# A fused two-block network kernel: branch weights split one filler ahead, four score banks, fillers in two halves inside the heads' outputs, forget gates projected first

## The edit

- A filler's branch weights are split (high part on ScalarE, low part on VectorE) at the end of the filler before; the first filler of each group has its split at a place of its own.
- Attention scores rotate through banks 0, 1, 2 and 4 instead of 0, 1 and 2. The transposes use banks 5 and 0 instead of 4 and 5, so before the second transpose TensorE waits for the exponentials that free bank 0.
- In `outputs`, the filler that followed a head is issued inside it: four of its eight gate steps after the second transpose, the other four after the fourth, its branch product at the end.
- The recurrence's units are projected in the order forget gates, output gates, then q and i; the first level's arguments and exponentials come before the first filler. That filler lies around the transposes of the values, and the second one moves from ahead of the recurrence into level 2.

```diff
@@ -397,6 +397,8 @@
 
+        SCORES, TURNS = (bank[0], bank[1], bank[2], bank[4]), (bank[5], bank[0])
+
         def token_rows(first, t):
@@ -790,7 +792,6 @@
                 nc.scalar.preload_act_table_set("exp_and_others")
-                branch_high(f)
                 act.wait_ge(unit_done, n.unit + rel + 1)
@@ -798,6 +799,8 @@
                 convert(rel + 2)
+                if f + 1 not in FIRST_FILLS:
+                    branch_high(f + 1)
 
@@ -834,7 +837,7 @@
                             act.wait_ge(nmax_ready, n.block + e + 1)
-                            nc.scalar.activation(at_["p"](h, a)[:, b * S:(b + 1) * S], bank[e % 3][:], ACT.Exp,
+                            nc.scalar.activation(at_["p"](h, a)[:, b * S:(b + 1) * S], SCORES[e % 4][:], ACT.Exp,
                                                  bias=nmax[:, col:col + 1],
@@ -844,7 +847,7 @@
                             act.wait_ge(head_done, n.head + h)
-                        nc.scalar.activation(at_["pt"](kc)[:], bank[4 + t % 2][:], ACT.Copy).then_inc(pt_ready[0], 1)
+                        nc.scalar.activation(at_["pt"](kc)[:], TURNS[t % 2][:], ACT.Copy).then_inc(pt_ready[0], 1)
                     if h % 2:
@@ -1090,6 +1093,7 @@
                 project("mla", 4, wk(4), 32)
+                branch_high(MLA_FILL)
                 roots(mla_norms(l))
@@ -1108,6 +1112,7 @@
                     project("diff", c, wk(c))
+                branch_high(DIFF_FILL)
                 parts([token_rows(DIFF_V, t) for t in range(TB)])
@@ -1121,17 +1126,17 @@
                 n.zbase = n.z
-                for c in range(6):
-                    project("hgrn", c, wk(c), func=ACT.Copy if c < 4 else ACT.Sigmoid)
-                parts([token_rows(H_V, t) for t in range(TB)])
-                for c in range(6, 10):
+                for c in H_ORDER[:6]:
                     project("hgrn", c, wk(c), func=ACT.Sigmoid)
...
                 nc.scalar.activation(wk(H_F, 4), wk(H_F, 4), ACT.Ln).then_inc(lnf_ready, 1)
+                for c in H_ORDER[6:]:
+                    project("hgrn", c, wk(c))
+                branch_high(H_FILL)
+                level_exps(2 * l, 0)
+                parts([token_rows(H_V, t) for t in range(TB)])
                 fill(H_FILL)
-                level_exps(2 * l, 0)
-                fill(H_FILL + 1)
                 recurrence(0, H_FILL_AT[0])
@@ -1364,12 +1369,13 @@
                 g = n.merge + f
-                branch_low(f)
                 dve.wait_ge(sig_ready, g + 1)
...
                 next_weights("gate", f)
+                if f + 1 not in FIRST_FILLS:
+                    branch_low(f + 1)
 
@@ -1396,7 +1402,7 @@
                             dve.wait_ge(score_ready, n.block + e + 1)
-                            nc.vector.tensor_reduce(nmax[:, col:col + 1], bank[e % 3][:], AX.X, ALU.max,
+                            nc.vector.tensor_reduce(nmax[:, col:col + 1], SCORES[e % 4][:], AX.X, ALU.max,
                                                     negate=True).then_inc(nmax_ready, 1)
@@ -1424,7 +1430,7 @@
                             dve.wait_ge(head_done, n.head + h)
-                        nc.vector.tensor_copy(at_["pt"](kc)[:], bank[4 + t % 2][:]).then_inc(pt_ready[1], 1)
+                        nc.vector.tensor_copy(at_["pt"](kc)[:], TURNS[t % 2][:]).then_inc(pt_ready[1], 1)
                     if h % 2:
@@ -1597,15 +1603,12 @@
                             .then_inc(hmerged, 1)
-                if p == 0:
-                    level_args(0, pair, 0)
-                    fill(H_FILL)
                 for lv in range(len(LEVELS)):
...
                     if lv == 0:
-                        fill((H_FILL + 1, H_FILL + 4)[p])
+                        fill((H_FILL, H_FILL + 4)[p])
                     if lv - 2 in fills:
@@ -1640,6 +1643,7 @@
                 ins.then_inc(kr_placed, 1)
+                branch_low(MLA_FILL)
                 normalise([latents, compressed])
@@ -1665,6 +1669,7 @@
                 next_weights("diff", 5)
+                branch_low(DIFF_FILL)
                 n.z += 6 + TB
@@ -1680,9 +1685,9 @@
 
-                for c in range(8):
+                for c in H_ORDER[:4]:
                     next_weights("hgrn", c)
-                n.z += 8 + TB
+                n.z += 4
                 dve.wait_ge(z_ready, n.z)
@@ -1690,10 +1695,15 @@
                 nc.vector.tensor_scalar(wk(H_F, 4), wk(H_F, 4), 2.0 ** -60, None, ALU.max).then_inc(f_ready, 1)
-                next_weights("hgrn", 8)
-                next_weights("hgrn", 9)
-                n.z += 2
+                for c in H_ORDER[4:7]:
+                    next_weights("hgrn", c)
                 dve.wait_ge(lnf_ready, l + 1)
+                level_args(0, 2 * l, 0)
+                for c in H_ORDER[7:]:
+                    next_weights("hgrn", c)
+                branch_low(H_FILL)
+                n.z += 6 + TB
+                dve.wait_ge(z_ready, n.z - TB)
                 recurrence(0, H_FILL_AT[0])
@@ -2053,16 +2063,16 @@
                             e = (h * mp + a) * TB + b
-                            if e >= 3:
-                                pe.wait_ge(exp_ready, n.block + e - 2)
+                            if e >= 4:
+                                pe.wait_ge(exp_ready, n.block + e - 3)
                             q_hi, q_lo = (part[:, b * P:(b + 1) * P] for part in q)
                             k_hi, k_lo = k
-                            dst = bank[e % 3][:]
+                            dst = SCORES[e % 4][:]
                             nc.tensor.matmul(dst, q_hi, k_hi, start=True, stop=False)
...
 
-                def outputs(h):
+                def outputs(h, f):
                     pe.wait_ge(p_scaled, (n.head + h + 1) * TB)
@@ -2071,7 +2081,7 @@
                         for b in range(TB):
-                            ins = nc.tensor.transpose(bank[4 + t % 2][:, b * P:(b + 1) * P],
+                            ins = nc.tensor.transpose(TURNS[t % 2][:, b * P:(b + 1) * P],
                                                       at_["p"](h, 0)[:, b * S + kc * P:b * S + (kc + 1) * P], ident)
@@ -2083,20 +2093,29 @@
                     turn(0)
-                    for kc in range(1, TB):
+                    if h + 1 < len(heads):
+                        pe.wait_ge(exp_ready, n.block + (h + 2) * mp * TB - 3)
+                    turn(1)
+                    if f is not None:
+                        gate(f, 0, 4)
+                    if h == 2:
+                        pe.wait_ge(o_ready, n.opair + 1)
+                    for kc in range(2, TB):
+                        weigh(kc - 2)
                         turn(kc)
-                        if kc == 1 and h == 2:
-                            pe.wait_ge(o_ready, n.opair + 1)
-                        weigh(kc - 1)
+                    if f is not None:
+                        gate(f, 4, DC)
+                    weigh(TB - 2)
                     weigh(TB - 1)
+                    if f is not None:
+                        branch(l, f)
                 scores(0)
...
                 for h in range(len(heads)):
-                    if h + 1 < len(heads):
+                    last = h + 1 == len(heads)
+                    if not last:
                         scores(h + 1)
-                    outputs(h)
-                    if h + 1 < len(heads):
-                        fill(l, fills + h + 1)
+                    outputs(h, None if last else fills + h + 1)
                 n.block += TB * mp * len(heads)
@@ -2264,14 +2283,13 @@
                 n.zbase = n.z
-                for c in range(6):
+                for c in H_ORDER:
                     project("hgrn", c)
-                pe.wait_ge(z_ready, n.z - 2)
+                gate(H_FILL, 0, 4)
+                pe.wait_ge(z_ready, n.z)
                 token_major([wk(H_I), wk(H_I + 1)])
-                for c in range(6, 10):
-                    project("hgrn", c)
-                fill(l, H_FILL)
-                fill(l, H_FILL + 1)
+                gate(H_FILL, 4, DC)
+                branch(l, H_FILL)
                 pe.wait_ge(z_ready, n.z)
@@ -2486,12 +2504,14 @@
 MERGES = len(BRANCHES) * DC
+H_ORDER = (4, 5, 6, 7, 8, 9, 0, 1, 2, 3)
 MIX_UNITS = [("fnet", 0), ("fnet", 1)] + [("mla", c_) for c_ in range(5)] + [("gate", f_) for f_ in range(0, 8)] + \
     [("diff", c_) for c_ in range(6)] + [("gate", f_) for f_ in range(8, 16)] + \
-    [("hgrn", c_) for c_ in range(10)] + [("gate", f_) for f_ in range(16, 32)] + [("out", d_) for d_ in range(DC)]
+    [("hgrn", c_) for c_ in H_ORDER] + [("gate", f_) for f_ in range(16, 32)] + [("out", d_) for d_ in range(DC)]
 MIX_UNIT = {what_: rel_ for rel_, what_ in enumerate(MIX_UNITS)}
 MLA_FILL, DIFF_FILL, H_FILL, H_DENSE = 0, 8, 16, 24
-H_FILL_AT = ({3: 18, 6: 19}, {4: 21})
+FIRST_FILLS = (MLA_FILL, DIFF_FILL, H_FILL, MERGES)
+H_FILL_AT = ({2: 17, 4: 18, 6: 19}, {4: 21})
 UNITS_OF = {"norm": 0, "ffn": 2 * FC + 3 * DC, "pool": 4, "fox": 33, "mix": len(MIX_UNITS)}
```

## The program it belongs to

```python
for l in range(DEPTH):
    h = rmsnorm(x, ln_mix[l])
    z = h @ w_in[l]
    (c_q, c_kv, k_rope, fnet_in, dq, dk, dv,
     hq, hi, hf_fwd, hf_bwd, hg, gate_logits) = split_cols(z, IN_WIDTHS)
    o_mla = mla_mixer(...)      # 4 heads: softmax(q k^T) v
    o_fnet = fnet_mixer(fnet_in)
    o_diff = diff_mixer(...)    # 4 heads: (softmax(q1 k1^T) - lam softmax(q2 k2^T)) v
    o_hgrn = hgrn2_mixer(...)   # two gated recurrences, f = lb + (1 - lb) sigmoid(z)
    merged = jnp.zeros_like(x)
    for n, o_branch in enumerate((o_mla, o_fnet, o_diff, o_hgrn)):
        gate = jax.nn.sigmoid(gate_logits[..., n * D_MODEL:(n + 1) * D_MODEL])
        merged = merged + gate * (o_branch @ w_branch[l, n])
    x = x + merged @ w_out[l]
    ...                         # then a gated feed-forward part
```

## The kernel as it stood

| what | value |
|---|---|
| time, median of 3 runs | 4112.22 us (4111.95 to 4112.43) |
| the profiled execution's own time | 4118.98 us |
| its span in the trace | 4117.2 us |
| mean granted TensorE clock | 0.949 of full speed |
| TensorE matmul busy | 3795.9 us, 92% |
| VectorE busy | 1901.4 us, 46% |
| ScalarE busy | 1441.7 us, 35% |
| chain of waits, TensorE's share | 80% (VectorE 9%, issue 4%, ScalarE 4%) |

### Its profile

One profiled execution on the slowest core, in us unless ns is written; L12 is line 12 of the kernel. 1 busy time (PEld: TensorE's weight loads), 2 busy tenths in 40 slices (PEclk: granted clock), 3 DMA queues, 4 the chain that ended last, 5 costly groups with the idle time before them and its releaser, 6 DMA issues.

```text
span 4117.2 us, 45152 instructions
## 1 busy us (share of the span) xinstructions
PE 3795.9 (92%) x16532; PEld 2966.7 (72%) x16532; DVE 1901.4 (46%) x2651; ACT 1441.7 (35%) x2140; POOL 253.0 (6%) x154
## 2 busy tenths in 40 slices
PE   6999599999999999999988987999998989699999
PEld 5888477878886777887656665788865657577887
DVE  6743666333334554333344456533335353754333
ACT  3222322232224543222434344432234344443221
POOL 1000200000000000000001001200001010120000
PEclk8999799999999999999998888999999989799999
DMA  7843177423332212334112121233331212122332
GB/s 258 257 124 98 62 245 245 123 88 97 97 94 71 57 53 86 96 97 120 48 37 63 34 63 45 81 98 97 94 101 43 55 39 65 33 73 87 96 94 86
DMA packets 639949, 390.86 MB, mean 95 GB/s; under 512 B 17856, under 2 KB 601408, under 8 KB 638656
## 3 DMA queue, kind: packets, MB, share of 16 engines
q1 hardware_dynamic: 634432, 376.82, 31.1%
q10 hardware_dynamic: 5376, 12.14, 0.8%
HBM read 386.81 MB, written 2.10 MB: 94 GB/s over the span
## 4 chain that ended last, share of the span: by engine, by line
PE 80%; DVE 9%; issue 4%; ACT 4%; DMA 2%; POOL 1%; SPq 0%; ACTq 0%; DVEq 0%; POOLq 0%
PE bank L1908 22%; PE bank L1909 21%; PE bank L1910 21%; PE bank L2081 2%; DMA work<-in_ada_w 2%; DVE ada_acc L1225 1%; PE bank L1923 1%; DVE w_lo L1208 1%; PE bank L2023 1%; PE bank L2042 1%; PE bank L1924 1%; PE bank L1925 1%; PE bank L2025 1%; ACT w_hi L709 1%; PE bank L2024 1%
## 5 line engine op out<-in xcount | busy, mean ns | idle before, releaser
L1208 DVE TENSOR_TENSOR w_lo<-stage,w_hi 128x1024 fp32r<-128x1024 f32 x571 | 700.0, 1226 | 1494.5 <-ACT w_hi L709 1494.3
L1908 PE MATMUL bank<-h_hi,w_hi 128*128 128x512 f32 x3064 | 1233.3, 403 | 47.2 <-DVE h_lo L1460 29.9
L1909 PE MATMUL bank<-h_lo,w_hi 128*128 128x512 f32 x3064 | 1210.2, 395 | 0.0
L1910 PE MATMUL bank<-h_hi,w_lo 128*128 128x512 f32 x3064 | 1208.7, 394 | 0.0
L709 ACT ACTIVATE w_hi<-stage 128x1024 fp32r<-128x1024 f32 x571 | 603.6, 1058 | 1265.5 <-PE bank L1910 1176.3
L1908 PEld LDWEIGHTS bank<-h_hi,w_hi 128*128 128x128 f32 x3064 | 586.1, 191 | 199.7 <-issue 36.5
L1909 PEld LDWEIGHTS bank<-h_lo,w_hi 128*128 128x128 f32 x3064 | 586.8, 192 | 128.8 <-issue 7.9
L1910 PEld LDWEIGHTS bank<-h_hi,w_lo 128*128 128x128 f32 x3064 | 585.8, 191 | 125.1
L1910 PE MATMUL bank<-a_hi,w_lo 128*128 128x512 f32 x1056 | 410.8, 389 | 0.0
L1908 PE MATMUL bank<-a_hi,w_hi 128*128 128x512 f32 x1056 | 410.8, 389 | 0.0
L1909 PE MATMUL bank<-a_lo,w_hi 128*128 128x512 f32 x1056 | 410.8, 389 | 0.0
(11 more groups left out here) (262 smaller groups left out, 3792.5 us busy)
## 6 DMA issues: line engine op xcount, KB each, us to landing
stage<-in_ffn_w_in SPq DMA_DIRECT2D x176, 512.0 KB, 3.8
stage<-in_w_in SPq DMA_DIRECT2D x108, 512.0 KB, 3.9
stage<-in_w_gate_up SPq DMA_DIRECT2D x88, 512.0 KB, 3.7
ada_stage<-in_ada_w SPq DMA_DIRECT2D x128, 256.0 KB, 4.6
work<-in_ada_w SPq DMA_DIRECT2D x128, 256.0 KB, 6.1
stage<-in_ffn_w_out SPq DMA_DIRECT2D x64, 512.0 KB, 3.6
stage<-in_w_down SPq DMA_DIRECT2D x32, 512.0 KB, 3.7
stage<-in_ffn_w_out SPq DMA_DIRECT2D x32, 384.0 KB, 3.0
```

Of the source, the lines that this page charges most:

```text
L1208: nc.vector.tensor_tensor(w_lo[:, w * WORDS:(w + 1) * WORDS], stage[:, slot * WORDS:(slot + 1) * WORDS], w_hi[:, w * WORDS:(w + 1) * WORDS ...
L1908: nc.tensor.matmul(dst, wh, chunk(hi, k), start=first and a == 0, stop=False)
L1909: nc.tensor.matmul(dst, wh, chunk(lo, k), start=False, stop=False)
L1910: ins = nc.tensor.matmul(dst, wl, chunk(hi, k), start=False, stop=last and a == len(ks) - 1)
```

## On the chip

New time over old: 0.9869, so faster.

| what | before | changed |
|---|---|---|
| time, median | 4112.09 us (4110.98 to 4112.43) | 4060.48 us (4059.71 to 4066.12) |
| ratio, 95% interval | | 0.9869 (0.9857 to 0.9881) |
| span of the profiled execution | 4117.2 us | 4058.9 us |
| mean granted TensorE clock | 0.949 | 0.954 |
| TensorE matmul busy | 3795.9 us | 3771.5 us, 93% |

The ratio is worth 53.9 us of 4112. The spans of the two profiled executions differ by 58.3 us (that of the kernel before took 4118.98 us by its own time, above the median), and the two mixers' own spans by 27.8 and 30.7 us (659.1 to 631.3 and 663.7 to 633.0), which is all of it. TensorE issues the same 16532 matmuls in 24 us less of busy time; the other 34 us of the 58 are idle time that it no longer has.

A forecast was written before the change was run, and what follows sets the result against it. TensorE was taken to bound the kernel, with waits to cover in two mixers: 14 + 9 + 3 + 3 + 2 = 31 us a mixer, cut to 28, so 56 for both, giving 4056 us (range 4020 to 4092).

The forecast's parts named there:

- Splits ahead at the remaining fillers: At the fillers outside the heads and HGRN terms, splitting branch weights one filler earlier saves 2 us a mixer.
- Four microseconds off each of three diff heads and 2 off the first: Diff heads: the split no longer holds the filler; the 25.7 us period falls to about 21 to 22, saving 14 us.
- The first level's arguments hide under projections: HGRN: with forget gates first, Ln and the first level's arguments run during projections, saving 9 us a mixer.
- a filler at level 2: HGRN recurrence: a filler placed at level 2 covers another 3 us of TensorE's waits a mixer.
- Small waits in the MLA heads: MLA heads: the change covers small waits of TensorE there, saving 3 us a mixer.
- The way to the other side: Late exponentials and softmax weights add 3 us to each of 12 heads: 4130 us; chance of slower 0.10.

## Looking back

### Why the prediction came out right in the sum and wrong in its parts

The forecast was 4056 us, made of 14 us a mixer in the diff heads, 12 in HGRN, 3 in the MLA heads and 2 from the splits elsewhere, cut from 31 to 28 us. The measured 4060.5 us lies in its range, and the traces give 27.8 and 30.7 us for the two mixers. That the sum came out is luck: it hid an error of 20 us a mixer in the diff heads and errors of about the same size the other way, which cancelled it.

**Main cause of the gain.** TensorE no longer waits for the low part of the branch weights: 30.2 us of such waits in the second mixer are gone. Some of it came back, as 5.3 us of waiting for the tanh of the filler before and 5.3 for the roped keys. In the whole span TensorE's idle time fell by 34 us and its matmul time, for the same matmuls, by 24, with the mean granted clock at 0.954 instead of 0.949. With the splits put back to the beginning of each filler, and nothing else, the kernel lost 33 us of its 54, and the wait was back at 42.0 us. The other two parts lost 28 us (both attentions put back) and 21 us (HGRN put back). The three losses sum to 82 us, more than the 54 that the whole change brought: the splits ahead and the new order of the heads need each other. Splits ahead lengthened the old heads from 75.7 to 80.5 us (MLA, 4.2 us of it matmul time at a granted clock of 0.89 instead of 0.95) and from 100.0 to 108.7 us (diff); in the new order they cost nothing (69.6 against 70.5 us with late splits) or up to 2 us (106.6 against 104.5 in the second mixer, 106.5 against 105.8 in the first).

**Splits ahead at the remaining fillers, forecast 2 us.** This is the term that was far too small. By the kernel with the splits put back, they made 9.1 us between the first filler and the MLA heads (69.1 to 60.0) and 7.1 us in HGRN's section (205.3 to 198.2); in the first mixer 5.2 and 8.7 us. Two things were missed. The wait of 30.2 us was spread over eleven places, most of them outside the heads, with single waits of 5.6, 5.0 and 6.9 us; their places, and not their total, would have shown it. The longest single wait was no guide either: the 6.9 us between the MLA heads and the diff heads came back as 5.3 us for the tanh, and that stage gained 1 us by the splits ahead in one mixer and nothing in the other. And the matmuls ran faster: in the stretch between the first filler and the MLA heads of the second mixer the granted clock was 0.91 with the waits and 0.98 without, and the matmuls' own time went from 55.5 to 50.9 us, half of the 9.1. In the first mixer it was 53.9 us, and the gain that much smaller.

**Four microseconds off each of three diff heads and 2 off the first, forecast 14 us.** This step failed; the diff heads got slower, 100.0 to 106.6 us, and all of it is idle time of TensorE. The forecast put TensorE's own work at about 20 us a head and took the wait for the split as what held the loop. But TensorE's matmuls took 93.2 of the 100.0 us before, 23 a head at a granted clock of 0.81, so at that clock covering waits could give 6.8 us in all, and the wait for the split was only 1.3 us of them. A head's round is set by VectorE and ScalarE: softmax weights, the filler's product, the next weight unit's low part, then the maxima and exponentials of the next head. It got longer in two ways.

The larger loss lies in one round, between the third and the fourth filler product of the stage: 25.7 us before, 29.2 in the changed kernel, with a wait of 6.2 us for the exponentials. It belongs to the new order of the heads. With the old order of the diff heads put back and the splits ahead this round was 27.1 us; with the new order kept and the splits put back to the beginning of each filler it was 30.7 us, and the diff heads took 104.5 and 105.8 us in the two mixers, still slower than the 100.0 of before. A part of it is the filler's second half, which delays the last output matmul of the second head and with it VectorE's copy of the outputs and the softmax weights behind it: put behind that matmul, it cut the wait from 6.2 to 3.5 us and the round to 26.4, though no gain in the kernel's time could be resolved.

The other loss is the split ahead, one more step in every round, ahead of the maxima. Alone it takes 0.42 us; there it takes 1.5 us, as GpSimd begins its merge of 2.2 us when the filler's product is ready. With this step moved behind the maxima in the diff heads alone, it took 0.41 us, TensorE's waits in the diff heads fell by 4.3 and 4.7 us in the two mixers, and the heads took 100.1 and 103.8 us. The kernel was 12.7 us faster than the changed one (ratio to before 0.9838 against 0.9869), of which these waits are 9; some 3 us are matmul time in a stretch that the edit does not touch.

By the Trainium skill's page "SBUF — State Buffer", section "Who interferes with whom", a VectorE instruction that reads two operands from SBUF contends with a GpSimd instruction that reads SBUF, and the one issued second is held until the first ends. The trace agrees: the split began at 3323.11 us, GpSimd ended at 3324.33 and the split at 3324.62. Of the 64 splits of the changed kernel 44 began while GpSimd was at work, and 42 of these took 1.48 to 1.52 us and ended 0.28 to 0.29 us behind it; the other 22, two of them begun beside GpSimd as well, took 0.41 to 0.43 us.

**The first level's arguments hide under projections, forecast 9 us, and a filler at level 2 covers another 3.** This nearly held, taken together. With HGRN's order put back the section was 7.1 us longer in the first mixer and 11.0 in the second, and the kernel 21 us slower, against 24 forecast. The recurrence's own waits hardly fell (31.3 to 30.7 us); the gain is that a filler of 6.8 us, which stood ahead of the recurrence, now runs inside it, in time that was waiting: with the order put back and the splits ahead these waits were 37.5 us. How the gain divides between the first level's arguments and the filler at level 2, no run tells.

**Small waits in the MLA heads, forecast 3 us.** They gained 6.1 us (75.7 to 69.6). The forecast named no more than small waits, and its size was low. TensorE's waits for the copies of the probabilities fell from 3.1 to 0.2 us, which half of the filler now covers, those for the exponentials from 4.8 to 3.5, and the matmul time by 1.8 us.

**The way to the other side.** It named the wait for the exponentials before the second transpose and VectorE coming late to the softmax weights behind half a filler, 3 us for each head that has a successor, 36 us in all. The second did happen, in one round of the diff heads (3.5 us longer). The first happened in the MLA heads alone, 3.5 us in three waits. The price of 36 us was too high: the diff heads lost 6.6 us a mixer in all, and the MLA heads gained.

### What to carry to other kernels

Read a wait by its places, not by its total, and ask at each place what else ends there: taking away waits of 1.3 us in a loop of 100 us cannot give 14, while the instruction that was moved may land on the loop's path. Early work for an engine belongs behind what the others are waiting for, and not merely as early as possible. Where removed parts cost more in sum than the whole brought, the parts depend on one another, and none should be judged or kept alone.

### What the runs showed of the hardware

- A VectorE subtraction of 128x256 took 0.42 us alone and 1.5 us when issued during a GpSimd merge of 2.2 us that was already running. In the changed kernel most of the 64 such splits are the long ones (median 1.49 us, against 0.42 before), and the 64 take 72.3 us in all, against 30.9. VectorE's busy time grew by 20 us only, since other steps got clear of the merges: the 16 low parts of the merged sums went from 26.3 to 13.1 us (14 of them ran beside GpSimd at 1.78 us each before, 2 in the changed kernel, where the others took 0.68).
- The same score matmuls of a head took 3.0 us or 5.5 us by the granted clock. Twelve ran at 0.99, nearly all at the level of 2.4 GHz; after a wait of 1.94 us for the exponentials the next twelve ran at 0.50, the level of 1.2 GHz. That wait did not bring the clock down: it was 1.00 from 3310.50 to 3324.00, with TensorE busy all that time, and had fallen to 0.50 when the wait began at 3324.20. In the kernel before no wait in the diff heads was above 1.2 us, and the granted clock there was 0.81 all the same. The twelve matmuls ahead of the wait, the wait, and the twelve behind it:

```profile
3321.15:3324.20 3.05, 3.05 (x13) 2.12 (x12) 2.83 (x3) 0.00 (x0) 2.06 (x1) 0.99 0.15 43
```

```profile
3324.20:3326.10 1.90, 0.00 (x1) 0.00 (x0) 1.90 (x4) 0.79 (x3) 0.13 (x1) 0.50 0.92 237
```

```profile
3326.10:3331.70 5.60, 5.55 (x13) 3.90 (x14) 3.02 (x6) 4.15 (x11) 0.00 (x0) 0.50 0.05 13
```

By the Trainium skill's page "TensorE: Matmul & The Clock Gate", section "What's actually happening", the chip grants TensorE a full or a half clock by how busy it has lately been; the first and the last of these windows show the two levels.
